# Latent attention: transposes of a head pair in two places, the mask added with the maximum, output chunks in the tail

**Profiler page.** How to read it: one execution, slowest core, us unless ns; L and a number is a source line. 1 busy time by engine, 2 the same in 40 slices (tenths; PEclk the granted TensorE clock), 3 DMA queues, 4 the chain that set the end, 5 groups by cost and what they waited for, 6 DMA issues and landing times.

```text
span 2012.2 us, 26368 instructions
## 1 busy us (share of the span) xinstructions
PE 1926.9 (96%) x9384; PEld 1615.0 (80%) x9384; DVE 1218.6 (61%) x1668; ACT 989.9 (49%) x1482; POOL 64.2 (3%) x94
## 2 busy tenths in 40 slices
PE   9999989999999999899999999978989999989998
PEld 7888777888788887688888887868878788878886
DVE  5554785555555568655555567887556556655564
ACT  5444665544544455654444446633355543334444
POOL 1000000000000000000000001010000012100000
PEclk9999999999999999899999999989989999999999
DMA  7555434665585553256565555422135543336453
GB/s 225 188 183 186 124 115 144 188 187 188 184 258 188 187 181 130 76 180 189 186 206 161 177 179 173 140 80 64 52 102 167 163 151 116 105 114 209 150 186 115
DMA packets 215891, 316.88 MB, mean 157 GB/s; under 512 B 16658, under 2 KB 115208, under 8 KB 215536
## 3 DMA queue, kind: packets, MB, share of 16 engines
q1 hardware_dynamic: 212704, 306.76, 48.7%
q0 software_dynamic: 3024, 8.75, 1.3%
q10 hardware_dynamic: 64, 0.02, 0.0%
HBM read 314.41 MB, written 3.16 MB: 158 GB/s over the span
## 4 chain that ended last, share of the span: by engine, by line
PE 86%; DVE 8%; ACT 4%; issue 1%; DMA 0%; SPq 0%; DVEq 0%; ACTq 0%
PE acc L780 50%; PE acc L785 24%; PE tp L740 3%; DVE w_lo L2071 2%; PE tp L1215 1%; PE tp L906 1%; PE mx L1215 1%; DVE arena L2563 1%; ACT w_hi L1433 1%; DVE arena L2316 1%; PE mx L1354 1%; PE mx L1355 1%; DVE x L2143 1%; PE mx L1270 0%; PE mx L1096 0%
## 5 line engine op out<-in xcount | busy, mean ns | idle before, releaser
L2071 DVE TENSOR_TENSOR w_lo<-w_raw,w_hi 128x1024 fp32r<-128x1024 f32 (+1 forms) x589 | 712.7, 1218 | 519.5 <-ACT w_hi L1433 517.7
L1433 ACT ACTIVATE w_hi<-w_raw 128x1024 fp32r<-128x1024 f32 (+1 forms) x589 | 612.8, 1047 | 564.1 <-PE acc L785 544.7
L780 PE MATMUL acc<-w_hi,norm_hi 128*128 128x512 f32 x1488 | 475.9, 401 | 4.1 <-DVE norm_lo L2090 3.5
L780 PE MATMUL acc<-w_hi,norm_lo 128*128 128x512 f32 x1488 | 461.9, 392 | 0.0
L785 PE MATMUL acc<-w_lo,norm_hi 128*128 128x512 f32 x1488 | 397.0, 389 | 0.0
L780 PEld LDWEIGHTS acc<-w_hi,norm_lo 128*128 128x128 f32 x1488 | 281.7, 190 | 60.2
L785 PEld LDWEIGHTS acc<-w_lo,norm_hi 128*128 128x128 f32 x1488 | 279.2, 188 | 58.5
L780 PEld LDWEIGHTS acc<-w_hi,norm_hi 128*128 128x128 f32 x1488 | 274.1, 191 | 59.5 <-issue 3.1
L780 PE MATMUL acc<-w_hi,inner_hi 128*128 128x512 f32 (+1 forms) x864 | 267.7, 391 | 6.6 <-DVE inner_lo L2090 5.1
L780 PE MATMUL acc<-w_hi,inner_lo 128*128 128x512 f32 (+1 forms) x864 | 263.2, 386 | 0.0
L785 PE MATMUL acc<-w_lo,inner_hi 128*128 128x512 f32 (+1 forms) x864 | 227.3, 385 | 0.0
(11 more groups left out here) (308 smaller groups left out, 1345.6 us busy)
## 6 DMA issues: line engine op xcount, KB each, us to landing
w_raw<-in_ffn_w_gu SPq DMA_DIRECT2D x352, 256.0 KB, 3.0
w_raw<-in_ffn_w_down SPq DMA_DIRECT2D x88, 512.0 KB, 4.5
w_raw<-in_pool_w_in SPq DMA_DIRECT2D x64, 512.0 KB, 3.6
w_raw<-in_gdn_w_in SPq DMA_DIRECT2D x48, 512.0 KB, 4.0
w_raw<-in_pool_w_out SPq DMA_DIRECT2D x32, 512.0 KB, 4.2
w_raw<-in_mla_w_in SPq DMA_DIRECT2D x26, 512.0 KB, 3.6
w_raw<-in_gla_w_in SPq DMA_DIRECT2D x24, 512.0 KB, 3.6
w_raw<-in_diff_w_in SPq DMA_DIRECT2D x24, 512.0 KB, 4.4
```

Of the source, the lines that this page charges most:

```text
L780: pe.matmul(acc_of(g, i, part, tok, 0, w), t[:, tile * SEQ + tok * P:tile * SEQ + (tok + 1) * P], b_hi, start=t is hi and k + kk == 0, sto ...
L1433: act.activation(slot(w_hi, g, i, p, 0, n), slot(w_raw, g, i, p, 0, n), ACT.Copy).then_inc(S["rounded"], 1)
L2071: dve.tensor_tensor(slot(w_lo, g, i, p, 0, n), slot(w_raw, g, i, p, 0, n), slot(w_hi, g, i, p, 0, n).bitcast(F32), ALU.subtract).then_inc( ...
```

**Starting point.**

- time, median of 3 runs: 2008.83 us (2008.31 to 2014.24)
- profiled execution: its time, its span: 2013.93 us, 2012.2 us
- mean granted TensorE clock: 0.984
- TensorE busy: 1926.9 us (96%)
- VectorE busy: 1218.6 us (61%)
- ScalarE busy: 989.9 us (49%)
- GpSimd busy: 64.2 us (3%)
- chain that ended last, by engine: PE 86%, DVE 8%, ACT 4%
- its largest lines: PE acc L780 50%, PE acc L785 24%, PE tp L740 3%
- stretch from 1590 to 1860 us (the pairs, the tail, the output product and the next stage's start): PE, DVE, ACT busy: 252.53, 164.17, 103.86 of 270 us, granted clock 1.00 in each part

**Task.**

```python
def mla_mixer(h, pos, w_in, q_norm_g, w_uq, kv_norm_g, w_ukv, w_out):
    B, S, _ = h.shape
    proj = h @ w_in
    cq, ckv, k_rope, gate = jnp.split(
        proj, [MLA_Q_LORA, MLA_Q_LORA + MLA_KV_LORA, MLA_Q_LORA + MLA_KV_LORA + MLA_ROPE], axis=-1)
    q = (rmsnorm(cq, q_norm_g) @ w_uq).reshape(B, S, MLA_HEADS, MLA_QK)
    kv = (rmsnorm(ckv, kv_norm_g) @ w_ukv).reshape(B, S, MLA_HEADS, MLA_NOPE + MLA_V)
    q_nope, q_rope = q[..., :MLA_NOPE], q[..., MLA_NOPE:]
    k_nope, v = kv[..., :MLA_NOPE], kv[..., MLA_NOPE:]
    q_rope = rope(q_rope, pos)
    k_rope = rope(k_rope[:, :, None, :], pos)
    q = jnp.concatenate([q_nope, q_rope], axis=-1)
    k = jnp.concatenate([k_nope, jnp.broadcast_to(k_rope, (B, S, MLA_HEADS, MLA_ROPE))], axis=-1)
    o = causal_block_attention(q, k, v).reshape(B, S, MLA_WIDTH)
    return (o * jax.nn.silu(gate)) @ w_out
...
        s = jnp.where(kpos[None, :] <= qpos[:, None], s, -jnp.inf)
        p = jax.nn.softmax(s, axis=-1)
        return jnp.einsum('bhqk,bhkd->bqhd', p.astype(v.dtype), v)
```

**Patch.** The pair's queries are turned after the first chunk, its rotated queries and keys after the second. The mask product goes: VectorE adds the mask while it takes the maximum (`tensor_tensor_reduce`), writes the negated sum to `e`, and ScalarE's exponential reads `e` in place with scale -1. The query vector is turned between chunks of the key product, the rotary key between gate chunks. The wait for the last gate block moves behind the first chunk of the first pair. In the tail, chunks 0 to 3 of the first half of the output product stand between the steps. Output tiles 0 to 3 move from `norm` to `inner`, and the next stage's first transposes come inside the second half of the output product.

```diff
-    mla = np.concatenate([future, np.broadcast_to(inv, (P, half))], axis=1)
+    mla = np.concatenate([np.zeros((P, P), np.float32), future, np.broadcast_to(inv, (P, half))], axis=1)
...
-        following = {st: nxt for st, nxt in zip(stages, stages[1:]) if st != "mla"}
+        following = dict(zip(stages, stages[1:]))
...
-            return (norm_t, k) if k < KD else (inner_t, first + k - KD)
+            if KD // 2 <= k < KD:
+                return norm_t, k
+            return inner_t, first + (k - KD if k >= KD else KD + k)
...
-            def finish(g, xt, need=None, between=None):
+            def finish(g, xt, need=None, between=None, first=0):
 
                 st = following.get(g.name.split(".")[0])
-                product(g, 0, xt, need=need, between=between)
+                for p in range(first, g.n):
+                    product(g, 0, xt, need=need, between=between, only=p)
                 product(g, 1, xt, between=lambda p: turn_x(st, (0, 1)) if p == 1 and st else None)
...
-                product(ckv_g, 0, norm_t)
+                c0 = see["tp_ready"].n
+
+                def turn_cq(p):
+
+                    if p == 0:
+                        wait_evacuated(pe, cq_g, 0, 1)
+                    for u in ((0, 1), (2,), (), ())[p]:
+                        turn_tokens(mla_t["cq"], MLA_QL, 2 * u)
+                product(ckv_g, 0, norm_t, between=turn_cq)
                 narrow(kr_g)
-                c0 = see["tp_ready"].n
-                wait_evacuated(pe, cq_g, 0, 1)
-                for u in range(MLA_QL // P // 2):
-                    turn_tokens(mla_t["cq"], MLA_QL, 2 * u)
-                turn_narrow(kr_g, mla_t["kr_t"])
-                product(gate_g, 0, norm_t)
+                product(gate_g, 0, norm_t, between=lambda p: turn_narrow(kr_g, mla_t["kr_t"]) if p == 0 else None)
...
-                def turn_pair(i):
+                def turn_q(i):
...
+                def turn_rope_and_k(i):
+
+                    kv = mla_t["kv"][:, i % 3 * TT * BANK:(i % 3 + 1) * TT * BANK]
                     pe.wait_ge(S["mla_roped"], i + 2)
...
-                            pe.matmul(bank(mx, h, c0, n), qr[:, it * P:(it + 1) * P], kz[:, h * SEQ:h * SEQ + n], start=False, stop=False)
-
-                            last = pe.matmul(bank(mx, h, c0 + n - P, P), ident[:, :], future, start=False, stop=True)
+                            last = pe.matmul(bank(mx, h, c0, n), qr[:, it * P:(it + 1) * P], kz[:, h * SEQ:h * SEQ + n],
+                                             start=False, stop=True)
...
-                wait_evacuated(pe, gate_g, 3)
+
+                def out_chunk(p):
+
+                    product(out_g, 0, lambda k: (*mla_o_tile(k)[0], mla_o_tile(k)[1]), need=lambda k: turned(o_units[k // 2]), only=p)
                 for i in range(pairs + 3):
                     def turns(p):
 
+                        if p == 0 and i == 0:
+                            wait_evacuated(pe, gate_g, 3)
                         if p == 0 and 0 <= i - 3:
                             turn_o(i - 3, o_unit[i - 3])
                         if p == 0 and 0 <= i - 1 < pairs:
-                            turn_unit[i - 1] = turn_pair(i - 1)
+                            turn_q(i - 1)
+                        if p == 1 and 0 <= i - 1 < pairs:
+                            turn_unit[i - 1] = turn_rope_and_k(i - 1)
...
+                    elif i == pairs:
+                        turns(0)
+                        out_chunk(0)
+                        turns(1)
+                    elif i == pairs + 1:
+                        out_chunk(1)
+                        turns(0)
                     else:
+                        out_chunk(3)
                         turns(0)
                     if 0 <= i - 2 < pairs:
                         turn_probs(i - 2)
                     if 0 <= i - 1 < pairs:
                         scores(i - 1, turn_unit[i - 1])
+                    if i == pairs + 1:
+                        out_chunk(2)
                     if 0 <= i - 2 < pairs:
                         o_unit[i - 2] = attend(i - 2)
-                finish(out_g, lambda k: (*mla_o_tile(k)[0], mla_o_tile(k)[1]), need=lambda k: turned(o_units[k // 2]))
+                finish(out_g, lambda k: (*mla_o_tile(k)[0], mla_o_tile(k)[1]), need=lambda k: turned(o_units[k // 2]), first=4)
...
-                            last = act.activation(e[:, h * 3 * P + c0:h * 3 * P + c0 + n], bank(mx, h, c0, n), ACT.Exp,
-                                                  bias=small[:, 4 + 2 * h + it:5 + 2 * h + it],
+                            masked = e[:, h * 3 * P + c0:h * 3 * P + c0 + n]
+                            last = act.activation(masked, masked, ACT.Exp, bias=small[:, 4 + 2 * h + it:5 + 2 * h + it], scale=-1.0,
...
-                            last = dve.tensor_reduce(small[:, 4 + 2 * h + it:5 + 2 * h + it], bank(mx, h, c0, n), AX_X, ALU.max, negate=True)
+                            last = dve.tensor_tensor_reduce(out=e[:, h * 3 * P + c0:h * 3 * P + c0 + n], in0=bank(mx, h, c0, n),
+                                                            in1=stage_const[:, 2 * P - n:2 * P], scale=-1.0, scalar=3.0e38, op0=ALU.add,
+                                                            op1=ALU.min, accum_out=small[:, 4 + 2 * h + it:5 + 2 * h + it])
```

More of the change, by code:

```diff
@@ L1307, in mla @@
                 kz, gate, qn, qr, kn, e, pt = (mla_t[n] for n in ("kz", "gate", "qn", "qr", "kn", "e", "pt"))
-                future = stage_const[:, 0:P]
                 need = norm("mla")
@@ L1331, in mla @@
                 pairs = MLA_H // 2
-                def turn_pair(i):
+                def turn_q(i):
                     q = mla_t["q"][:, i % 2 * TT * 2 * MLA_QK:(i % 2 + 1) * TT * 2 * MLA_QK]
-                    kv = mla_t["kv"][:, i % 3 * TT * BANK:(i % 3 + 1) * TT * BANK]
                     wait_evacuated(pe, pairs_g, i, 0)
                     turn([(q[:, (tok * 2 + h) * MLA_QK:(tok * 2 + h) * MLA_QK + P], h * SEQ + tok * P) for h in range(2) for tok in range(TT)])
+                def turn_rope_and_k(i):
+                    kv = mla_t["kv"][:, i % 3 * TT * BANK:(i % 3 + 1) * TT * BANK]
                     pe.wait_ge(S["mla_roped"], i + 2)
@@ L1993, in mla @@
                                            ACT.Square, accum_out=stat[:, 8 + tok:9 + tok]))
+                for u in range(MLA_QL // P // 2):
+                    hi_part(inner_t, 2 * u, lambda k: ROWS["mla_q"] + k)
+                    feed.to(ckv_g.chunk(0, 2 + u) + 1)
                 feed.before_evac(ckv_g, 0)
@@ L2003, in mla @@
                 see["mla_root"].up(act.activation(stat[:, 14:16], stat[:, 10:12], ACT.Sqrt, bias=eps[:, :], scale=1.0 / MLA_KVL))
-                for u in range(MLA_QL // P // 2):
-                    hi_part(inner_t, 2 * u, lambda k: ROWS["mla_q"] + k)
                 plain_units(1)
@@ L2009, in mla @@
                     feed.before_evac(gate_g, i)
-                    if i == 1:
+                    scaled_evac(gate_g, i, mla_t["gate"], MLA_H * MLA_DV, ACT.Silu)
+                    if i == 0:
                         for u in range(MLA_KVL // P // 2):
                             hi_part(inner_t, MLA_QL // P + 2 * u, lambda k: ROWS["mla_kv"] - MLA_QL // P + k)
-                    scaled_evac(gate_g, i, mla_t["gate"], MLA_H * MLA_DV, ACT.Silu)
                 plain_units(1)
@@ L2029, in mla @@
                         dst, k = mla_o_tile(2 * (i - 3))
+                        if i == pairs + 2:
+                            feed.to(out_g.chunk0 + 5)
                         hi_part(dst, k)
+                        if i == pairs + 1:
+                            feed.to(out_g.chunk0 + 4)
                     if 0 <= i - 1 < pairs:
@@ L2732, in mla @@
                 cq_g, ckv_g, kr_g, gate_g, pairs_g, out_g = (G[f"mla.{n}"] for n in ("cq", "ckv", "kr", "gate", "pairs", "out"))
-                small, ang, turns = mla_t["small"], mla_t["ang"], mla_t["turns"]
+                small, ang, turns, e = mla_t["small"], mla_t["ang"], mla_t["turns"], mla_t["e"]
                 half = MLA_ROPE // 2
@@ L2743, in mla @@
                 for tok in range(TT):
-                    step.up(dve.tensor_scalar(ang[:, tok * half:(tok + 1) * half], stage_const[:, P:P + half],
+                    step.up(dve.tensor_scalar(ang[:, tok * half:(tok + 1) * half], stage_const[:, 2 * P:2 * P + half],
                                               mla_t["posf"][:, tok:tok + 1], None, ALU.mult))
@@ L2768, in mla @@
                 scaled(cq_g, 0, 1, mla_t["cq"], MLA_QL, BANK, rstd)
+                for u in range(MLA_QL // P // 2):
+                    lo_part(inner_t, 2 * u, lambda k: ROWS["mla_q"] + k)
+                    feed.to(ckv_g.chunk(0, 2 + u) + 1)
                 scaled(ckv_g, 0, 0, mla_t["ckv"], MLA_KVL, 0, rstd)
@@ L2772, in mla @@
                 r_cq, r_ckv = small[:, 16:18], small[:, 18:20]
+                take_narrow(kr_g, mla_t["kr"])
```

(3 more changed lines are left out.)

**Outcome.** Run time went down by 1.4%.

The changed kernel took 1982.8 us (median of 4 runs, 1977.42 to 1983.55) against 2008.94 us (4 runs, 2008.31 to 2014.24) beside it: the ratio is 0.9855 with the interval 0.9841 to 0.9869, some 29 us less (26 to 32).

The account below looks back on a forecast made before the run. TensorE was taken to bound the latent-attention stage at the full granted clock. The four terms, 7 + 12 + 5 + 1 = 25 us saved, led to a forecast of 1984 us, range 1979 to 1991.

Parts of the forecast that it names:

- Mask products: Score tiles of the pairs: mask products go, 0.22 us from start to start, four a pair, eight pairs: 7 us.
- Waits of transposes: Transposes of arena data in the stage: waits lose 14.5 us, 12 taken back by two places and output chunks in the tail.
- Waits ahead of the pairs: Before the pairs: 4.3 us for the turned query vector, 1.5 us for the last gate block; 5 of 5.8 taken.
- The next stage's start: Next stage's first wait of 1.5 us shrinks by about 1, its first transposes coming inside the output product.
- VectorE as the one to pay: Masked maximum on VectorE: 0.1 us more for each of four a pair, in an engine not waited for.
- The strongest case against: VectorE's in-order steps and a much slower masked maximum cost TensorE 4 us a pair: 25 us lost, 2017 us.
- about the same: ScalarE's reading of SBUF after the change: at about the same price.

**Why the prediction was right, and which terms were too small.**

**The main cause.** TensorE bounds the latent-attention stage, and the change takes work and waits off it: the stage shrank from 311.35 to 280.54 us in the traces, and the kernel from 2008.94 to 1982.8 us (ratio 0.9855, 0.9841 to 0.9869). The largest share is the pair's transposes in two places: with them put back together, the stage was 12.52 us longer and the kernel took 1993.37 us. With the mask back on TensorE the stage was 7.14 us longer, with the query vector turned after the key product 5.58, with no output chunks in the tail and no early transposes of the next stage 6.30.

**The books close.** The stage has three stretches: the head (up to the first pair of heads), the rounds (one a pair) and the tail (the emptying of the pipeline, the output product and the next stage's start). Two of the runs that put one part back, that of the pair's transposes and that of the tail, contain a fall of TensorE's clock of 1.7 us each, which the kernel before did not have at those places. So 7.1 + 10.9 + 5.6 + 4.6 = 28.2 us. The kernel before spends another 2.4 us in the head (74.02 against 71.61 us with only the query vector put back); it has two waits there that this run lacks, 1.5 us for the last gate block and 0.6 us for the buffer of the rotary key, which the key vector's split now empties one gate block earlier. That makes 30.6 of the 30.81 us. The last 2.4 us are a remainder with two waits read from the traces beside it; no run put those two back alone.

**Mask products, 7 us forecast: right.** It was taken from the distance of starts (0.22 us). A mask product's own length in the trace of before is 0.39 us, which overlaps with the next product and would have given some 12 us. 7.14 us measured.

**Waits of transposes, 12 us forecast: a little too small.** The idle column of the transposes fell by 12.3 us (14.5 to 2.2), of which 0.6 us belongs to the head. What came back when single parts were undone is some 14 to 15 us in rounds and tail: 10.9 in the rounds, without the clock's share, where the column shows 8.8 us more with the pair's transposes put together, and some 3.6 of the tail's 4.6, where it shows 2.7 more beside the 1 us of the next stage's start. In a round with the transposes together the column shows 1.26 us, and the round is 1.6 us longer. The forecast took idle time for the price of a wait; the distance from the start of the transposes to the start of the next product is the price. It also put the wait of 1.07 us ahead of the query-vector units of a late pair; it stands in the third pair's round, ahead of the rotated queries, behind the output unit whose buffer they need.

**Waits ahead of the pairs, 5 us forecast: the term that was too small, 8.0 measured.** Idle time there was 6.0 us in the trace of before: 3.64 for the query vector's buffers, 0.22 and 0.63 around the rotary key, 1.51 for the last gate block. The forecast put 4.3 us down to the query vector, which holds the 0.63, and this 0.63 stood in its 14.5 us of transposes too; it took 5 us back, and all 6.0 went. What it missed above all is the clock behind the gap of 3.64 us: it set out from the full granted clock in the whole stage, which its rows showed only from 1590 us on. Busy times by stretch in the kernel before, the clock third from the end:

```profile
1572.40:1574.00 1.60, 1.60 (x6) 1.26 (x5) 1.21 (x4) 1.31 (x2) 0.00 (x0) 0.50 0.00 0
```

At a granted clock of 0.50 at first, the first gate chunk took 4.30 us (1572.45 to 1576.75), the next one 2.72: 1.6 us for the clock. The other 0.4 us was not followed to its rows. The products behind a gap have to be looked at too, not the gap alone. The Trainium skill says in "TensorE: Matmul & The Clock Gate", What's actually happening, that an array that was idle is clocked at 1.2 GHz and released by activity; the head's trace agrees (0.50, then 1.00).

**The next stage's start, 1 us: right by its wait.** Its first wait is 0.5 us in place of 1.5; no run undid it by itself.

**VectorE as the one to pay: it did not.** The strongest case against put 4 us a round on its order and a slow masked maximum. The rounds hold 98.15 us of VectorE's work in 133.05 us, and TensorE is idle for none of it. The masked maximum of 256 columns took 420 ns where the plain one took 414, with 83 ns for reading the result: 0.09 us more, and 0.1 was the estimate. The case against adds up to 2016 us (2008.83 - 25 + 8 x 4), where it says 2017. The Trainium skill says in "VectorE: DVE Perf Modes", Two Vector instructions with no wait between them, that an operation with an accumulator output is two instructions; the trace agrees, with these 420 and 83 ns. ScalarE's exponential out of SBUF cost 493 ns in place of 465 out of PSUM, a little more than "about the same", and nothing waited for it.

**The time.** 1984 us was forecast and 1982.8 measured, closer than the terms deserve, and by luck: they sum to 25 us, and the stage gave 30.8. The profiled spans differ by 31.1 us (2012.2 to 1981.1), nearly all of it in the stage. The medians differ by 26 us, as executions of one kernel lie up to 6 us apart and the profiled one of the kernel before (2013.93 us) was 5 us above its median; the ratio's interval, 26 to 32 us, holds both. Seven later executions of the kernel before have a median of 2012.0 us, 29 us above the changed kernel: the 2008.83 us from which the forecast subtracted lay low, and that hid the 5.8 us missing from its sum.

**What to carry to other kernels.**

Where units share two buffers, put them where the engine that empties the buffers has the length of a weight chunk for it: a pair's three units and one of the output in one place cost 1.6 us a round, the same four, two in each of two places, waited for nothing. Price a wait by the distance between the starts of the work on either side of it, and read the clock of what follows. Where executions scatter more than the effect, compare the same stretch of work in two traces, from one named instruction to another.

**What the runs showed of the hardware.**

Gaps of TensorE alike in length were or weren't followed by the lower clock. A gap of 3.64 us was followed by it in both kernels that have it, the one before and the one with the query vector turned after the key product (0.50 and 0.51). With the pair's transposes together, a wait of 1.92 us in the round that turns the second pair was followed by it (0.68 over the next 5.3 us), one of 1.82 us at the same place in the kernel before was not:

```profile
1654.94 0.63 PE L740 MATMUL tp<-ident,arena 128*128 128x128 f32 x4 [1.82 <-DVE arena L2098]
```

```profile
1655.30:1660.00 4.70, 4.70 (x29) 4.66 (x28) 2.98 (x4) 0.99 (x2) 0.00 (x0) 1.00 0.57 183
```

Nor did the tail of the kernel before lose its clock, while the tail without output chunks did (0.55 for 3.8 us) behind the same waits of 0.70, 1.07, 0.19 and 0.55 us:

```profile
1777.90:1781.80 3.90, 3.85 (x27) 3.68 (x28) 1.55 (x4) 0.88 (x4) 0.00 (x0) 1.00 0.02 4
```

Each fall cost 1.6 to 1.7 us. The Trainium skill says of a kernel's start that the number of matmuls at the lower clock differs from run to run, as the watch on activity runs free of the kernel ("TensorE: Matmul & The Clock Gate", What's actually happening); that this decides in these gaps too, no run here shows. So a part that fills gaps may be worth 1.6 us more or less than its gaps in any one trace.
